# Filter weights and decay table loaded ahead of the sum of squares; memory tokens four pieces earlier, one weight slot fewer

## The edit

In GpSimd's loop over the filters the sum of squares of filter f moves behind the loads of the weights of filter f + 1 and, for f = 1, of the second decay table. Each load keeps its own wait (taps of f + 1 filters formed; two filters multiplied by the decay). The slot CONFORMER is given up, so that 16 slots are left; its place is used by the second half of the memory tokens alone, which waits for the Conformer half and x2 to be finished and for no piece. DECAY may hold pieces up to OUT0 + 2. The memory tokens are issued ahead of piece OUT0 + 18, which is Q0 + 2, in place of Q0 + 6.

```diff
--- before.py
+++ after.py
@@ -82,13 +82,13 @@
 
 
 
-SLOTS_AT = tuple(5 + 8 * n for n in range(10)) + (85, 93, 101, 109, 117, 149, 157)
+SLOTS_AT = tuple(5 + 8 * n for n in range(10)) + (85, 93, 101, 109, 117, 149)
 FIRST_SLOTS = 10
-TOKENS0, TOKENS1, SPECTRUM0, SPECTRUM1, SPECTRUM2, DECAY, CONFORMER = range(FIRST_SLOTS, len(SLOTS_AT))
+TOKENS0, TOKENS1, SPECTRUM0, SPECTRUM1, SPECTRUM2, DECAY = range(FIRST_SLOTS, len(SLOTS_AT))
 JOIN_AT = {TOKENS0: PIECE_AT["proj3", 1], TOKENS1: PIECE_AT["proj3", 3], SPECTRUM0: PIECE_AT["proj2", 1],
-           SPECTRUM1: PIECE_AT["proj2", 3], SPECTRUM2: PIECE_AT["proj3", 2], DECAY: PIECE_AT["proj1", 3],
-           CONFORMER: PIECE_AT["proj3", 1]}
-MEM_AT = Q0 + 6
+           SPECTRUM1: PIECE_AT["proj2", 3], SPECTRUM2: PIECE_AT["proj3", 2], DECAY: PIECE_AT["proj1", 3]}
+LAST_PIECE_THERE = OUT0 + 2
+MEM_AT = OUT0 + 18
 
 
 def slot_plan():
@@ -97,7 +97,7 @@
     plan, held, uses = [], {}, {}
     free_at = {slot: JOIN_AT.get(slot, slot - FIRST_SLOTS) for slot in range(len(SLOTS_AT))}
     for i in range(PIECES):
-        usable = [slot for slot in free_at if slot not in (DECAY, CONFORMER) or i < Q0]
+        usable = [slot for slot in free_at if slot != DECAY or i <= LAST_PIECE_THERE]
         slot = min(usable, key=lambda n: (free_at[n], n))
         plan.append((slot, uses.get(slot, 0), held.get(slot)))
         uses[slot], held[slot], free_at[slot] = uses.get(slot, 0) + 1, i, i
@@ -335,17 +335,18 @@
                 elif slot == DECAY:
 
                     sp.wait_ge(taps_windowed, FILTERS)
-                elif slot == CONFORMER:
+                sp.dma_start(slots[slot][:, :], weights[i]).then_inc(landed[slot], 16)
+
+            def load_tokens(g):
+                sp.dma_start(xg_all[:, 4 * g:4 * g + 4, :], x_all_t[:, 4 * g:4 * g + 4, :]).then_inc(x_landed[g], 16)
+
+            def load_memory(t):
+                if t == 0:
+                    sp.wait_ge(piece_used, HELD[DECAY] + 1)
+                else:
 
                     sp.wait_ge(conf_done, 8)
                     sp.wait_ge(x2_done, 1)
-                sp.dma_start(slots[slot][:, :], weights[i]).then_inc(landed[slot], 16)
-
-            def load_tokens(g):
-                sp.dma_start(xg_all[:, 4 * g:4 * g + 4, :], x_all_t[:, 4 * g:4 * g + 4, :]).then_inc(x_landed[g], 16)
-
-            def load_memory(t):
-                sp.wait_ge(piece_used, HELD[(DECAY, CONFORMER)[t]] + 1)
                 sp.dma_start(mem_sb[:, t, :], mem_n[:, t, :]).then_inc(mem_landed[t], 16)
 
             sp.dma_start(xg_all[:, 0:2, :], x_all_t[:, 0:2, :]).then_inc(first_tokens_landed, 16)
@@ -427,11 +428,11 @@
             pool.dma_start(ident[:, :], ident_c).then_inc(consts_landed, 16)
             pool.dma_start(fold[:, :], fold_c).then_inc(consts_landed, 16)
             for f in range(FILTERS):
-                sum_filter(f)
                 if f + 1 < FILTERS:
                     load_w_filt(pool, f + 1)
                 if f == 1:
                     load_decay(pool, 1)
+                sum_filter(f)
                 if f + 1 < FILTERS:
                     load_skip(f + 1)
                 if f == 0:
```

More of the change, by code:

```diff
@@ L337, in load_piece @@
                     sp.wait_ge(taps_windowed, FILTERS)
-                elif slot == CONFORMER:
-                    sp.wait_ge(conf_done, 8)
-                    sp.wait_ge(x2_done, 1)
                 sp.dma_start(slots[slot][:, :], weights[i]).then_inc(landed[slot], 16)
@@ L347, in load_memory @@
             def load_memory(t):
-                sp.wait_ge(piece_used, HELD[(DECAY, CONFORMER)[t]] + 1)
+                if t == 0:
+                    sp.wait_ge(piece_used, HELD[DECAY] + 1)
+                else:
+                    sp.wait_ge(conf_done, 8)
+                    sp.wait_ge(x2_done, 1)
                 sp.dma_start(mem_sb[:, t, :], mem_n[:, t, :]).then_inc(mem_landed[t], 16)
```

## The program it belongs to

```python
p = rms_norm(x, g_mix) @ w_in                      # 2048 -> 5120 columns
u = a * sigmoid(gate)                              # Conformer half: GLU,
y_conf = silu(layer_norm(depthwise_conv(u, 31)))   # conv of 31 taps
k2 = (sin_mlp(features) @ w_filt) * exp(-t * deltas)   # Hyena: 2 orders x 2 directions x 1024
k2 = k2 * rsqrt(sum(k2 * k2, axis=0) + EPS)            # "sum of squares"
z = x2 * fft_conv(x1 * fft_conv(v, k2[0]), k2[1])      # zero padded to 2*SEQ, plus a skip term
x = x + concat(y_conf, z) @ w_out
q, k, v = rms_norm(x) @ w_q, rms_norm(mem) @ w_k, rms_norm(mem) @ w_v   # 256 memory tokens
x = x + softmax(q @ k.T / sqrt(512)) @ v @ w_o                          # 4 heads
gate, val = split(rms_norm(x) @ w_up)                                   # 2 x 5632
x = x + (silu(depthwise_conv(gate, 3)) * val) @ w_down
return rms_norm(x, g_final)
```

## Baseline

| | |
|---|---|
| measured, median of 3 | 906.48 us (902.23 to 906.88) |
| profiled execution, span of its slowest core | 902.3 us (cores 895.0 to 902.3) |
| TensorE busy | 705.7 us, 78% |
| VectorE, ScalarE, GpSimd busy | 216.4, 96.8, 55.9 us |
| HBM read | 276.44 MB, 307 GB/s over the span |
| chain that ended last | DMA 59%, TensorE 33%, VectorE 4% |
| loads of pieces | 251 of 1024 KB, median 32.9 us to landing |

### Profiler output for the unedited kernel

The page is one execution under the profiler, slowest core; times in us unless marked ns, Lnnn a source line. Parts: engine busy times, 40 slices in busy tenths (PEclk is TensorE's granted clock), DMA queues, the critical chain, the costliest instruction groups (busy, mean ns, idle before and its releaser), DMA issues.

```text
span 902.3 us, 6895 instructions; the slowest of 8 cores (895.0 to 902.3 us)
## 1 busy us (share of the span) xinstructions
PE 705.7 (78%) x2948; PEld 302.1 (33%) x2948; DVE 216.4 (24%) x271; ACT 96.8 (11%) x149; POOL 55.9 (6%) x52
## 2 busy tenths in 40 slices
PE   4999889999999997889977666666766666666665
PEld 3764445575752332446322111111211111111111
DVE  3865557783425110210001000000000000000001
ACT  2221121002210510101001010000000000000010
POOL 2323220220200000001000000000000000000000
PEclk9999987888888999989999999999999999999999
DMA  8999986648486899999999999999999999999994
GB/s 251 297 346 297 355 280 207 232 141 292 160 276 228 268 332 342 346 330 327 345 347 330 344 341 348 327 341 347 344 325 338 349 335 335 345 344 333 337 347 181
DMA packets 40438, 277.16 MB, mean 307 GB/s; under 512 B 5047, under 2 KB 5080, under 8 KB 7768
## 3 DMA queue, kind: packets, MB, share of 16 engines
q1 hardware_dynamic: 38496, 271.35, 88.8%
q0 software_dynamic: 1440, 5.24, 2.2%
q10 hardware_dynamic: 472, 0.13, 0.1%
HBM read 276.44 MB, written 0.26 MB: 307 GB/s over the span
## 4 chain that ended last, share of the span: by engine, by line
DMA 59%; PE 33%; DVE 4%; ACT 1%; issue 1%; POOL 1%; ACTq 0%; DVEq 0%; SPq 0%
DMA slot<-weights 55%; PE ps L521 12%; PE ps L481 6%; PE ps L470 4%; PE ps L565 3%; PE ps L865 2%; DMA decay_sb<-decay 2%; PE ps L825 2%; DMA w_filt_sb<-w_filt 1%; DMA w_sb<-w 1%; PE ps L596 1%; PE ps L630 1%; PE ps L553 1%; POOL taps L417 1%; PE ps L644 0%
## 5 line engine op out<-in xcount | busy, mean ns | idle before, releaser
L481 PE MATMUL ps<-slot,xf_t 128*64 128x512 f32 x704 | 173.5, 614 | 92.6 <-DMA slot<-weights 92.3
L521 PE MATMUL ps<-xg_all,slot 128*128 128x256 f32 x512 | 128.6, 416 | 0.6 <-DVE xg_all L1197 0.4
L470 PE MATMUL ps<-slot,h_ff 128*64 128x512 f32 x352 | 85.2, 604 | 48.1 <-DMA slot<-weights 46.9
L481 PEld LDWEIGHTS ps<-slot,xf_t 128*64 128x64 f32 x704 | 44.3, 138 | 214.3 <-DMA slot<-weights 141.4
L521 PEld LDWEIGHTS ps<-xg_all,slot 128*128 128x128 f32 x512 | 106.9, 210 | 25.1 <-issue 8.2
L470 PEld LDWEIGHTS ps<-slot,h_ff 128*64 128x64 f32 x352 | 22.3, 136 | 110.2 <-DMA slot<-weights 66.1
L1499 DVE TENSOR_TENSOR ffn_product<-ps,par 128x384 f32<-128x384 f32 x11 | 6.1, 558 | 188.3 <-PE ps L913 188.3
L1134 ACT ACTIVATE gate_val<-ps,rstd_masked 128x512 f32<-128x512 f32 x11 | 7.6, 687 | 358.6 <-PE ps L481 358.6
L1510 DVE TENSOR_TENSOR h_ff<-ps,gate_silu 128x128 f32<-128x128 f32 x11 | 3.2, 293 | 175.6 <-ACT gate_silu L1140 175.6
L470 PE MATMUL ps<-slot,o_t 128*64 128x512 f32 x128 | 30.1, 601 | 10.9 <-DMA slot<-weights 10.8
L470 PE MATMUL ps<-slot,q_t 128*64 128x512 f32 x128 | 30.3, 601 | 9.0 <-DMA slot<-weights 8.3
(11 more groups left out here) (197 smaller groups left out, 555.7 us busy)
## 6 DMA issues: line engine op xcount, KB each, us to landing
slot<-weights SPq DMA_DIRECT2D x251, 1024.0 KB, 32.9
mem_sb<-mem_n SPq DMA_DIRECT2D x2, 1024.0 KB, 10.7
xg_all<-x_all_t SPq DMA_DIRECT2D x3, 512.0 KB, 13.7
w_filt_sb<-w_filt POOLq DMA_DIRECT2D x6, 256.0 KB, 9.8
slot<-weights SPq DMA_DIRECT2D x2, 512.0 KB, 9.2
decay_sb<-decay SPq DMA_DIRECT2D x1, 1024.0 KB, 23.6
skip_sb<-skip POOLq DMA_DIRECT2D x4, 256.0 KB, 9.5
decay_sb<-decay POOLq DMA_DIRECT2D x1, 1024.0 KB, 16.6
```

What stands on the lines that cost most here:

```text
L470: mm = pe.matmul(ps[rows(g), banks + b, :], stationary, w[:, c:c + HALF], start=start, stop=stop)
L481: mm = pe.matmul(ps[rows(g), bank, :], stationaries(k, g), w[:, c:c + HALF], start=start and k == 0, stop=stop and k == 1)
L521: mm = pe.matmul(ps[:, bank + t // 2, (t % 2) * S:(t % 2 + 1) * S], w[:, c:c + P], xg_all[:, 4 * q + k, :], start=(q == 0 and k == 0 and t ...
```

## Timing with the edit

The kernel now needs 1.4% less time.

The changed kernel took 892.07 us (median of 4 runs, 891.38 to 893.59), the kernel before 905.04 us (902.23 to 906.88). The ratio is 0.9862, with a 95% interval of 0.9829 to 0.9894: 1.4% or about 12.5 us faster.

A forecast was written before the change was run, and what follows sets the result against it. TensorE was taken as busy between 110 and 300 us, the full DMA engines as the bound from about 300 us. Terms -5 - 11.7 + 3.0 + 0.5, about -13 us, gave 893 us from 906.5, range 887 to 901.

The forecast's parts named there:

- From 300 us on the end follows the weight stream: From about 300 us DMA engines are full, TensorE waits for weights; the end moves by as much as the stream's lead.
- The memory wait gives 11.7 us: SyncE's queue, 280 to 300 us: without the memory tokens' wait of 22.0 us, DMA idle time is filled, -11.7 us.
- the lost slot takes 3.0 us: Just before the memory pause, one 1 MB load drops out of the stretch; at 349 GB/s, +3.0 us.
- What does the work is the wait, not the place: Memory tokens in SyncE's queue: second half waits for no piece, pieces behind follow one by one, filling 11.7 us idle.
- The filter loads give 5 us on all TensorE work up to 300 us: At 110 to 120 us: last filter's weights, issued ahead of GpSimd's sum, land before they are needed, -5 us.
- The decay table lands before it is needed: Its load started at 78.84 us behind a sum; issued ahead, it lands in time, with no separate size.
- The clock costs 0.5 us: TensorE's granted clock, 0.85 at 110 to 120 us, may stay down longer with less idle time, about +0.5 us.
- The way to slower: Filter weights' wait replaced by an equal one, stream idles elsewhere, only the missing slot counts: 3 us, 909.5 us; slower 0.04.

The follow-up runs named there:

- the memory part alone: Changed kernel with the loads put back behind the sum of squares, 16 slots and memory tokens as changed: 895.25 us, ratio 0.9929 to the kernel before.

## Afterwards

### Why the prediction of 893 us was right, and which steps of it were not

The forecast was 893 us and the kernel took 892.07 us, 12.5 us less by the ratio 0.9862 (0.9829 to 0.9894). The main cause is the removed wait: the second half of the memory tokens used to wait in SyncE's queue for the thirteenth piece of w_out and held all weight loads behind it for 22.0 us, in which the DMA engines ran dry. Their share at 260 to 300 us went from 0.70 to 1.00, 12 us of DMA time. With that wait alone put back (the tokens again four pieces later, as before the change) the median rose from 891.92 to 900.99 us, 9.1 us, and cores that ran at the same clock took 6 to 10 us longer. The rest is from the filter loads. That the sum came out within 1 us of the time is in part luck: several of its terms were off in opposite directions, and it started from 906.5 us, a median of 3, where 19 runs of the kernel before gave 904.48 us.

- *From 300 us on the end follows the weight stream.* Right: DMA share 0.99 to 1.00 there in both kernels, and what the wait added to the idle time of the DMA engines at 240 to 320 us, 6 to 10 us, came out as 6 to 10 us at the end, on cores at any clock.
- *The memory wait gives 11.7 us, the lost slot takes 3.0 us.* The net, 8.7 us, was about right: from the filter loads alone (900.33 us) to the full change (892.07 us) it is 8.3 us by the medians of all runs and 5.3 us by those behind the ratios (897.32 us), between cores of the same clock 6 to 10 us, and by the ratio of the kernel with the memory part alone, 0.9929, it is 6.4 us with an interval of 3 to 10 us. The two terms were each too large, and their errors offset each other. Removing the wait gave 6 to 10 us: with 16 slots the pause of the DMA engines that the wait makes at 260 to 300 us is 4 to 10 us and not 12. The slot cost nothing that can be told from zero: 900.99 us with 16 slots and the wait, 900.33 us with 17 and the wait. The missing load does show in its place, but the pause behind it is shorter for it: on the cores with a clock of 0.81 from 20 us on, the mean idle time of the DMA engines went from 9.3 us (17 slots) to 13.2 us (16) at 230 to 260 us, and from 10.3 to 7.4 us at 260 to 300 us.
- *What does the work is the wait, not the place.* The prediction put it on the wait, and the run bears it out: with the tokens issued four pieces later again, as before the change, but without the wait, the kernel took 891.92 us.
- *The filter loads give 5 us on all TensorE work up to 300 us.* About right as a sum and wrong as told. With the loads moved ahead and nothing else changed the kernel took 900.33 us against 904.48 us, 4.2 us by the medians, and 8.2 us (4 to 12) by the ratio 0.9909; added to the memory part they took it from 895.25 to 892.07 us, 3.2 us. But no group of cores of like clock showed 5 us. Cores with full clock until 110 us reached w_out 14 us earlier and more (at 255 to 260 us with the loads behind the sum; with them ahead of it at 239 to 246 us, and at 227 to 236 us where the clock hardly fell), as the pause went, its tail at half clock with it, and the clock then held until 140 us or longer. Cores whose granted clock was 0.81 from 20 us on had no pause to lose, even with the loads behind the sum: TensorE busy 30.00 of 30 us at 110 to 140 us. They reached w_out at about 254 to 257 us either way. The time is that of the slowest core, and in the changed kernel's profile it is one of these. So what the loads give to the time is that no core is left in the slow group with the pause; with the memory part in both, that group took 888.9 us in the mean and the cores down from 20 us on, with the loads ahead, 886.8 us.
- *The decay table lands before it is needed.* The pause for it was counted at nothing, and the step held only in part. Before, VectorE waited 2.0 to 3.0 us for it on all eight cores and TensorE stood idle for as long; after, nobody waited on the cores at 0.81, but on the four at full clock VectorE's wait for it at 76 to 108 us was 0 to 3.4 us.
- *The clock costs 0.5 us.* This is the term that failed, in its sign too. The 0.85 that it was read from was made by the pause: TensorE stood idle for 5 us from 112 us on, then ran at 0.50 of the clock (1.2 GHz) until 120 us, and was back at 1.00 afterwards. On the eight cores before, the stretch at half clock cost 1.6 to 2.8 us of TensorE's work, an estimate from busy time and clock in steps of 0.5 us; without the pause it is gone. Where the fall to 0.81 lies moves the start of w_out by up to 30 us (227 to 257 us among cores of kernels with the same filter loads), and it favours the change on some cores and does nothing on others. The term was taken from one window of one core, which couldn't show it.
- *The way to slower, a new wait in place of the weights' wait and 3 us for the slot.* It didn't happen: TensorE's longest wait for filter weights at 60 to 140 us is 0.5 us on the cores after, and was 5.0 to 5.8 us on those before.

The Trainium skill, page "TensorE: Matmul & The Clock Gate", Part 1, describes a peak-current limiter that takes TensorE to 13/16 of 2.4 GHz, a whole die at a time. The level agrees, 0.81 in these rows; the whole die does not: in the changed kernel's profile cores 0 and 1 kept full clock until 140 us while cores 2 and 3 of the same die had 0.81 from 20 us on. The measurement decides.

Open stays what share of the 12.5 us is the filter loads': 3 to 4 us by the medians of all runs. By the ratios of either part alone, 8.2 us (4 to 12) for the loads and 6.4 us (3 to 10) for the memory part, the two can't be ranked; that the memory part is the larger rests on the medians, on the DMA share and on the cores of like clock. What starts the early fall on some cores was not found; it came with the loads on either side of the sum.

### What to carry to other kernels

Look in the DMA queue's own waits for a small load that waits for something late: it holds every load behind it, and costs as much DMA idle time as the engines need to run dry behind it, which here was 12 us of a 22 us wait. Removing the wait was worth 6 to 10 us, a slot more or less and four places in the queue nearly nothing. For a pause of TensorE, read more than one core: one that exists only at full clock may be missing on just the core that sets the end.

### What was not expected of the hardware

On all twelve cores that had full clock at 110 us and then paused for the filter weights, 3.8 to 5.8 us long (8 of the kernel before, 4 of the kernel with the memory part alone), the granted clock went to 0.50 (1.2 GHz) in the pause or within 1 us of its end, stayed there for 3 to 7 us, most of them with TensorE busy again, was back at 1.00 for 3 to 8 us, and fell to 0.81 at 123 to 128 us. Of the 22 cores with full clock at 110 us and the loads ahead of the sum, none fell to 0.81 for long there: 10 did so at 140 us and 12 hardly at all, with w_out started at 239 to 246 us and 227 to 236 us. That the pause brings the fall to 0.81 on is argued from these counts and not shown by a run of its own. The cores of a pair (0 and 1, 2 and 3, 4 and 5, 6 and 7) went alike in all six profiles; in two of them, the filter loads alone and the memory part alone, cores 0 to 3 had the early fall and cores 4 to 7 had not, which is by die as well.
